# Retention in other PSUM banks, its last head in another order, a norm spread over two projections, and constant products of TensorE at four stage changes

## The diff under test

The v tiles go to banks 6, 7, 0, 1, and gate, attention and output product to banks 2, 3, 0, 1. The last head attends directly behind its v, then comes its gate with the mean inside, and the variance and the turn move to the first half of head 2's output product; its mean and variance are now taken from sums that GpSimd makes, as for the other heads. `keep_warm` multiplies constants into bank 7 (nobody reads the result): 1 matmul ahead of the column sums, 2 ahead of the turn and 5 behind it, at the norms of f0, S5, f1 and f3. Half of the steps of f2's norm in the context half move from the input projection to the output projection.

```diff
-        def norm_sum(e, n, b):
-
+        def keep_warm(e, n):
+
+            claim(e, 7)
+            for _ in range(n):
+                e.matmul(BK[7][:, 0:256], con("ident"), cst[:, 0:256], start=True, stop=True)
+            bank[7] = None
+
+        def norm_sum(e, n, b, warm=False):
+
+            if warm:
+                keep_warm(e, 1)
             claim(e, b)
             bank[b] = (act, ("root", n.tag))
             w = con("one1024")[:, 0:1]
...
-        def norm_turn(e, n, b, last=None):
-
+        def norm_turn(e, n, b, last=None, warm=False):
+
+            if warm:
+                keep_warm(e, 2)
             e.wait_ge(*vec.of(("rs", n.tag)))
             spread(e, b, n.st, n.nt).then_inc(*pe.up(("turned", n.tag)))
             assert n.b == b
             bank[b] = (vec, last or ("xs", n.tag, 7))
+            if warm:
+                keep_warm(e, 5)
...
+        VB, GB = [6, 7, 0, 1], [2, 3, 0, 1]
...
                 for q in gemm_tok(e, ("v", h), w_ret(h) + 4, 4, lambda k, tt: HH[:, k, tt * 128:tt * 128 + 128],
-                                  lambda k, tt: HL[:, k, tt * 128:tt * 128 + 128], xw, [0, 1, 2, 3], lambda tt: (act, ("vv", h, tt))):
+                                  lambda k, tt: HL[:, k, tt * 128:tt * 128 + 128], xw, VB, lambda tt: (act, ("vv", h, tt))):
...
             def gate(h):
-                run(gemm(e, ("g", h), w_ret(h) + 8, 4, 8, hh, hl, xw, L, [0, 1, 2, 3], lambda m: (act, ("sg", h, m))))
+                return gemm(e, ("g", h), w_ret(h) + 8, 4, 8, hh, hl, xw, L, GB, lambda m: (act, ("sg", h, m)))
...
                 for j in range(4):
-                    claim(e, j)
+                    claim(e, GB[j])
                     e.wait_ge(*act.of(("vv", h, 3)))
                     for mt in range(4):
                         e.wait_ge(*vec.of(("st", h, mt)))
-                        mm = e.matmul(BK[j][:, mt * 128:L], r.vv[:, mt, j * 128:j * 128 + 128], r.St[:, mt, :L - 128 * mt],
+                        mm = e.matmul(BK[GB[j]][:, mt * 128:L], r.vv[:, mt, j * 128:j * 128 + 128], r.St[:, mt, :L - 128 * mt],
                                       start=(mt == 0), stop=(mt == 3))
                     mm.then_inc(*pe.up(("o", h, j)))
-                    bank[j] = (act, ("O", h, j))
+                    bank[GB[j]] = (act, ("O", h, j))
...
             def mean(h):
                 claim(e, 4)
-                if h < 3:
-                    e.wait_ge(*pool.of(("osum", h, 3)))
-                    e.matmul(BK[4][:, :], con("one512"), ssq[:, :], start=True, stop=True).then_inc(*pe.up(("mean", h)))
-                else:
-                    for j in range(4):
-                        e.wait_ge(*act.of(("O", h, j)))
-                        mm = e.matmul(BK[4][:, :], con("one512"), r.O[:, j, :], start=(j == 0), stop=(j == 3))
-                    mm.then_inc(*pe.up(("mean", h)))
+                e.wait_ge(*pool.of(("osum", h, 3)))
+                e.matmul(BK[4][:, :], con("one512"), ssq[:, :], start=True, stop=True).then_inc(*pe.up(("mean", h)))
                 bank[4] = (vec, ("oc", h, 3))
 
             def var(h):
                 claim(e, 5)
-                w = con("one512")[:, 0:1]
-                if h < 3:
-                    e.wait_ge(*pool.of(("vsum", h, 3)))
-                    token_sums(e, 5, ssq, w, True, True).then_inc(*pe.up(("var", h)))
-                else:
-                    for j in range(4):
-                        e.wait_ge(*act.of(("osq", h, j)))
-                        token_sums(e, 5, pr[j % 2], w, j == 0, j == 3).then_inc(*pe.up(("var3", j), *([("var", h)] if j == 3 else [])))
+                e.wait_ge(*pool.of(("vsum", h, 3)))
+                token_sums(e, 5, ssq, con("one512")[:, 0:1], True, True).then_inc(*pe.up(("var", h)))
                 bank[5] = (act, ("oroot", h))
...
                 return gemm(e, ("out", h), w_ret_out(h), 8, 4, lambda k: r.oh[:, k, :], lambda k: r.ol[:, k, :],
-                            lambda e, k: e.wait_ge(*vec.of(("ol", h, k))), L, [0, 1, 2, 3], lambda m: (vec, ("x", ("out", h), m)))
+                            lambda e, k: e.wait_ge(*vec.of(("ol", h, k))), L, GB, lambda m: (vec, ("x", ("out", h), m)))
...
-            gate(1)
+            run(gate(1))
             attend(1)
             qkv(2, lambda: mean(1), lambda: var(1), lambda: turned(1))
             run(out(1))
-            gate(2)
+            run(gate(2))
             attend(2)
             qkv(3, lambda: mean(2), lambda: var(2), lambda: turned(2))
-            gate(3)
             attend(3)
-            for m in out(2):
+            for m in gate(3):
                 if m == 1:
                     mean(3)
-                if m == 5:
+            for m in out(2):
+                if m == 0:
                     var(3)
-            turned(3)
+                if m == 3:
+                    turned(3)
             run(out(3))
             end(pe, "ret")
...
-                    e.activation(r.vv[:, tt, :], BK[tt][:, :], ACT.Copy).then_inc(*act.up(("vv", h, tt)))
-
-            def gate(h):
+                    e.activation(r.vv[:, tt, :], BK[VB[tt]][:, :], ACT.Copy).then_inc(*act.up(("vv", h, tt)))
+
+            def gate(h, beside=lambda m: None):
...
                 for m in range(4):
                     hi(e, last_unit(("g", h), m, 8) + 2)
+                    beside(m)
                     e.wait_ge(*pe.of((("g", h), m)))
                     if h:
                         e.wait_ge(*vec.of(("ol", h - 1, m)))
-                    e.activation(r.sg[:, m, :], BK[m][:, :], ACT.Silu).then_inc(*act.up(("sg", h, m)))
+                    e.activation(r.sg[:, m, :], BK[GB[m]][:, :], ACT.Silu).then_inc(*act.up(("sg", h, m)))
...
-                    if h < 3 and j == 0:
+                    if j == 0:
                         e.wait_ge(*pe.of(("mean", h)))
                         e.activation(ssq[:, :], r.O[:, 0, :], ACT.Square).then_inc(*act.up(("osq", h, 0)))
                         continue
-                    if h < 3 and j == 3:
+                    if j == 3:
                         e.wait_ge(*pool.of(("vsum", h, 1)))
-                    if h == 3 and j >= 2:
-                        e.wait_ge(*pe.of(("var3", j - 2)))
                     e.activation(pr[j % 2][:, :], r.O[:, j, :], ACT.Square).then_inc(*act.up(("osq", h, j)))
...
                 if h < 2:
                     out(h)
-                gate(h + 1)
+                    gate(h + 1)
                 attend(h + 1)
-            hi(e, last_unit(("out", 2), 1, 4) + 2)
-            squares(3)
-            hi(e, last_unit(("out", 2), 5, 4) + 2)
+            gate(3, lambda m: squares(3) if m == 2 else None)
+            hi(e, last_unit(("out", 2), 0, 4) + 2)
             root(3)
             out(2)
             high(3, base[("out", 3)])
...
                 for m in range(8):
                     lo(e, last_unit(("out", h), m, 4) + 2)
-                    add_to(e, ("out", h), m, m % 4, X, L, 0, 2)
+                    add_to(e, ("out", h), m, GB[m % 4], X, L, 0, 2)
...
-            for m in range(2):
+            for m in range(4):
+                lo(e, last_unit(("g", 3), m, 8) + 2)
+                if m == 2:
+                    centred(3)
+            for m in range(8):
                 lo(e, last_unit(("out", 2), m, 4) + 2)
-                add_to(e, ("out", 2), m, m % 4, X, L, 0, 2)
-            centred(3)
-            for m in range(2, 6):
-                lo(e, last_unit(("out", 2), m, 4) + 2)
-                add_to(e, ("out", 2), m, m % 4, X, L, 0, 2)
-            for m in range(6, 8):
-                lo(e, last_unit(("out", 2), m, 4) + 2)
-                add_to(e, ("out", 2), m, m % 4, X, L, 0, 2)
-                if m == 6:
+                add_to(e, ("out", 2), m, GB[m % 4], X, L, 0, 2)
+                if m == 1:
                     inverse(3)
             gated(3, base[("out", 3)])
...
-            for h in range(3):
+            for h in range(4):
...
-            norm_sum(e, n_s5, 5)
-            norm_turn(e, n_s5, 5)
+            norm_sum(e, n_s5, 5, True)
+            norm_turn(e, n_s5, 5, None, True)
...
         CONTEXT = {3: (0,), 5: (1, 2, 3), 6: (4, 5, 6), 7: (7, 8, 9)}
         EARLY = {0: (0,), 3: (1,), 4: (2, 3), 5: (4, 5), 6: (6, 7), 7: (8, 9)}
+        SPREAD_IN = {0: (0,), 4: (1,), 5: (2,), 6: (3,), 7: (4,)}
+        SPREAD_OUT = {1: (5,), 2: (6,), 3: (7,), 4: (8,), 5: (9,)}
...
-            norm_sum(e, n_f0, 5)
-            norm_turn(e, n_f0, 5)
+            norm_sum(e, n_f0, 5, True)
+            norm_turn(e, n_f0, 5, None, True)
...
-            norm_sum(e, n_f1, 5)
-            norm_turn(e, n_f1, 5)
+            norm_sum(e, n_f1, 5, True)
+            norm_turn(e, n_f1, 5, None, True)
...
-            norm_sum(e, n_f3, 5)
-            norm_turn(e, n_f3, 5)
+            norm_sum(e, n_f3, 5, True)
+            norm_turn(e, n_f3, 5, None, True)
...
-            even_act(e, v_c, "e", lambda e, m: [norm_step_act(e, n_f2, 6, i) for i in EARLY.get(m, ())])
```

(29 more changed lines are left out.)

## The computation

```python
# first block, layer 0; rms_norm over the 1,024 features
h = rms_norm(x) * (1.0 + sc1) + sh1
q, k, v, g = ...                      # 4 heads: q, k of 256, v and g of 512 columns each
q, k = rotary(q, pos), rotary(k, pos)
o = retention(q, k, v)                # per head: (q k^T * decay) v
y = (group_norm(o) * silu(g)) @ w_out # mean and variance over a head's 512 columns
x = x + g1 * y
x = x + g2 * conv_ffn(rms_norm(x) * (1.0 + sc2) + sh2, ...)
# layer 1: s5_mixer, conv_ffn; then a final rms_norm
# second block, layer 0: the even mixer, on the 512 tokens and then on 256 context tokens
x   = x   + g1  * even_mixer(modulate(x, ...), ...)
ctx = ctx + cg1 * even_mixer(modulate(ctx, ...), ...)
x   = x   + g2  * conv_ffn_2(modulate(x, ...), ...)
# layer 1: neighbourhood attention, conv_ffn_2
```

## Baseline

| what | before |
|---|---|
| median of 3 executions | 3098.82 us (3096.73 to 3102.41) |
| the profiled execution | 3094.08 us, span 3092.3 us |
| TensorE busy | 2954.3 us (96%) |
| VectorE busy | 1803.3 us (58%) |
| ScalarE busy | 1100.4 us (36%) |
| GpSimd busy | 399.9 us (13%) |
| mean granted clock of TensorE | 0.971 |

### Profiler output for the unedited kernel

How to read it: one execution, slowest core, us unless ns; L and a number is a source line. 1 busy time by engine, 2 the same in 40 slices (tenths; PEclk the granted TensorE clock), 3 DMA queues, 4 the chain that set the end, 5 groups by cost and what they waited for, 6 DMA issues and landing times. The chain is left out here.

```text
span 3092.3 us, 37685 instructions
## 1 busy us (share of the span) xinstructions
PE 2954.3 (96%) x15108; PEld 2457.2 (79%) x15108; DVE 1803.3 (58%) x2518; ACT 1100.4 (36%) x1569; POOL 399.9 (13%) x384
## 2 busy tenths in 40 slices
PE   5999998999999999999999999999999999999999
PEld 4777776788888878888768787888998887778887
DVE  7355445866556566766545488664774436554443
ACT  3222234323333333323423332334553436542322
POOL 0000001376671100000001000000000102100000
PEclk9999998999999999999989899999999999999999
DMA  6443322355557555554324356553563431123332
GB/s 263 130 143 109 102 96 83 118 173 178 170 184 244 185 165 157 156 151 141 118 62 122 110 174 190 187 184 111 162 186 108 141 97 57 31 85 101 96 96 82
DMA packets 123312, 421.01 MB, mean 136 GB/s; under 512 B 21521, under 2 KB 21521, under 8 KB 122369
## 3 DMA queue, kind: packets, MB, share of 16 engines
q1 hardware_dynamic: 102096, 369.67, 38.7%
q0 software_dynamic: 11056, 41.95, 4.1%
q10 hardware_dynamic: 9984, 6.97, 0.7%
HBM read 401.31 MB, written 19.86 MB: 136 GB/s over the span
## 5 line engine op out<-in xcount | busy, mean ns | idle before, releaser
L121 DVE TENSOR_TENSOR wl<-raw,wh 128x1024 fp32r<-128x1024 f32 x506 | 658.2, 1301 | 582.3 <-ACT wh L118 560.8
L112 PE MATMUL bk<-HH,wh 128*128 128x512 f32 x2176 | 862.4, 396 | 23.0 <-DVE HL L133 13.4
L112 PE MATMUL bk<-HL,wh 128*128 128x512 f32 x2176 | 855.6, 393 | 0.0
L112 PE MATMUL bk<-HH,wl 128*128 128x512 f32 x2176 | 854.8, 393 | 0.0
L118 ACT ACTIVATE wh<-raw 128x1024 fp32r<-128x1024 f32 x506 | 531.0, 1050 | 436.3 <-PE bk L112 429.1
L112 PEld LDWEIGHTS bk<-HH,wh 128*128 128x128 f32 x2176 | 414.2, 190 | 116.7 <-DVE HL L133 15.5
L112 PEld LDWEIGHTS bk<-HH,wl 128*128 128x128 f32 x2176 | 413.8, 190 | 87.8
L112 PEld LDWEIGHTS bk<-HL,wh 128*128 128x128 f32 x2176 | 414.4, 190 | 85.7 <-issue 0.7
L124 DVE CUSTOM_DVE_ANT_0 ttr<-ar,cB 128x1024 f32<-128x1024 f32 x240 | 309.1, 1288 | 2.2
L112 PE MATMUL bk<-gh,wh 128*128 128x512 f32 x704 | 275.3, 391 | 6.1 <-DVE glE L121 5.5
L112 PE MATMUL bk<-gh,wl 128*128 128x512 f32 x704 | 274.6, 390 | 0.0
(11 more groups left out here) (303 smaller groups left out, 3896.3 us busy)
## 6 DMA issues: line engine op xcount, KB each, us to landing
raw<-in_wts_dram SPq DMA_DIRECT2D x506, 512.0 KB, 3.6
ar<-in_ada_dram SPq DMA_DIRECT2D x176, 512.0 KB, 4.3
first<-in_ada_dram SPq DMA_DIRECT2D x16, 512.0 KB, 15.3
F_d<-CA POOLq DMA_DIRECT2D x8, 512.0 KB, 5.2
E_d<-stg POOLq DMA_DIRECT2D x16, 256.0 KB, 5.1
M_d<-K_d POOLq DMA_DIRECT2D x8, 512.0 KB, 10.4
EB<-E_d POOLq DMA_DIRECT2D x8, 512.0 KB, 6.0
EB<-M_d POOLq DMA_DIRECT2D x8, 512.0 KB, 7.4
```

Source lines behind the costliest of these rows:

```text
L112: return Nothing() if self.e is None else self.e.matmul(*a, **k)
L121: return Nothing() if self.e is None else self.e.tensor_tensor(*a, **k)
```

## On the chip

New time over old: 0.9853, so faster.

The changed kernel takes 3051.76 us (median of 4 executions, 3049.14 to 3059.13) against 3097.78 us before (also a median of 4; the one further up is of 3): the ratio is 0.9853, 95% interval 0.9831 to 0.9875. The profiled execution took 3049.14 us, its span is 3047.3 us, and TensorE's mean granted clock, as the two profiles give it, rose from 0.971 to 0.979. In both profiles that clock changes between two values, 1.00 and 0.50: in the kernel before the matmuls of 512 columns took 0.63 us each where it was 0.50 (465.3 to 468.7 us) and 0.39 us each where it was 1.00 (from 469.6 us). The busy time does not tell the two apart: from 464.69 to 469.10 us, at 0.50, TensorE was busy for all 4.41 us.

The account below looks back on a forecast made before the run. The prediction took TensorE, busy 96% of the span, to bound the kernel. Its terms, 19 + 4 + 5 + 4 + 3 = 35 us, gave 3064 us, 8 times in 10 between 3050 and 3079 us.

Parts of the forecast that it names:

- The waits at the banks: Retention, v and gate: TensorE's waits for VectorE's rotation (13.9 us) and ScalarE's copies of v (5.8 us) go, about 19 us.
- The clock behind those waits: Retention: after such gaps the clock lies low for a while; an estimated 4 us comes back from that.
- The last head: Last head's statistics: with GpSimd summing first, the mean falls from 3.59 to 1.02 us, the variance alike; 5 us.
- the first term: PSUM banks of the retention: about 19 us of TensorE's waits go, and 4 us of low clock after them.
- the chain behind head 2's output product: Last head: its chain there stays, since VectorE still takes it up after the last sum; no gain claimed.
- The constant products: Four stage changes: nearly all inside idle time, about 2 us each if they hold the clock; 4 us taken over four.
- The context half: Context half: 5.6 us of TensorE waiting for ScalarE, whose steps move later; 3 us taken.

## Review

### Why the prediction was right in direction and short in size

The forecast was 3064 us (3050 to 3079), a gain of 35 us; measured were 3051.76 us, 46 us less than before: inside the range, near its lower end. **The main cause is the retention's PSUM banks**, for which TensorE no longer waits: with the new banks alone the kernel took 3068.24 us against 3098.6 us (ratio 0.9896, 0.9878 to 0.9915), 26 to 38 us of the gain. The forecast fell 11 us short for the larger part because it costed a wait by its length and left out, or put too low, the work at half the clock (0.50) behind it: by about 4.8 us at the banks, 2 us at the last head and 1.9 us in the context half. (The lead below is how much earlier than in the kernel before the same instruction starts.)

- *The waits at the banks* were forecast to vanish, 13.9 us for the rotation of k and 5.8 us for the copies of v. They did: neither is among the waits of the changed kernel, and with the banks alone nothing came back further on. The place was partly wrong: of the three waits for copies of v only one (1.2 us) stood ahead of a gate, the other two (2.3 us each) ahead of the output product of the head before, which takes the same banks. Both lists are needed: with only v moved the kernel took 3082.13 us, since the product behind v then waited 8.8 us for v's copies instead of 5.8 us.
- *The clock behind those waits* was put at 4 us, without a sum behind it; this is the first mis-sized term. With the banks alone the lead in the last gate is 28.5 us, of which 13.9 + 5.8 = 19.7 us were waits, so about 8.8 us were TensorE at half the clock behind them. The granted clock agrees: up to there it was at 0.50 for 17.1 us in the kernel before (6.8 us at head 0, whose wait was 5.0 us, and 3.4 us each at the waits of 3.0 us of heads 1 and 3 and at one of 2.3 us for v's copies) and for none with the new banks. Constant products in the gaps of v alone, the waits left as they were, raised the granted clock of the four v to 1.00 and cut them from 110.00 to 104.67 us: 5.3 us of it shown by itself. Together the waits, of 1.2 to 5.0 us, cost about half as much again as their length (8.8 us for 19.7 us), but not each: one of 3.0 us, at head 2, cost almost nothing more (clock 1.00).
- *The last head* was put at 5 us, from its mean (3.59 to 1.02 us) and a variance "alike". The stretch gave 9.4 us in the trace, among it the 1.2 us at the last gate that the first term counts already, less a new wait of 0.8 us; the order with GpSimd's sums alone gave about 8 us (5 to 12, ratio 0.9973). The forecast had the sums right (the variance went from 4.01 to 0.95 us, so 5.6 us for both), but left out the wait for the sum of X that followed the variance (1.55 us) and the half clock there. The granted clock was 0.50 from 462.3 to 469.1 us: it fell while the variance's products of one output column were still running, ahead of the wait, and the matmuls behind the wait ran 4.4 us at 0.50, which cost about 2 us. The forecast that the chain behind head 2's output product stays was right: the wait for the last head's low halves was 7.9 us in four and is 8.8 us in four.
- *The constant products* were put at 4 us and gave about that: with them alone the ratio is 0.9985 (1 to 8 us) and the lead grew by 4.7 us over the four changes, with the granted clock in the stretches of the four changes at 0.81 to 1.00 where it had been 0.71 to 0.80. They filled the idle time and bought back only a part of the clock, as forecast. At f3 in the changed kernel they gave nothing: the products ahead of the turn delayed it (the lead fell from 44.9 to 43.7 us), and the better clock behind it only made that good (44.9 us again).
- *The context half* was put at 3 us, about half of the one visible wait of 5.6 us. It gave 8.0 us in the trace and about 8 us alone (ratio 0.9974). What was wrong here: about half of the wait was expected to stay, for which the forecast gave no reason. But ScalarE was paced by pairs of steps, the second waiting 1.39 us for VectorE, at 3.96 us per tile; one step per tile costs 2.88 us and fits beside TensorE's work, so the whole wait went, and with it 1.9 us of the low clock behind it (0.50 from 1704.8 to 1711.6 us before, 1.00 over the same products in the changed kernel), less 1.8 us that the later steps cost at the start of f2.

The four parts alone come to 32 + 8 + 8 + 5 = 53 us by their ratios and to 30.4 + 5.7 + 9.9 + 2.5 = 48.5 us by their medians, against 46 us together; within the intervals they add up. Of the 4.6 us of lead that are lost between the context half's v and f3's turn, 1.8 us go where the FFN f2 begins (48.3 to 46.5 us), and 1.9 us go there too with the spread steps alone (6.7 to 4.8 us): TensorE's waits for the squares of the context, `ctm`, are 4.4 us in both kernels against 3.6 us before, since ScalarE now makes the later steps among them (a tile there takes it 3.35 us instead of 3.12 us), and the clock behind those waits is at 0.50 for 6.8 us in both instead of 3.4 us. The products ahead of f3's turn take 1.3 us; what took the last 1.5 us stays open.

### What to carry to other kernels

A short wait of the engine that bounds the kernel can cost its length and then the low clock behind it, here together about half as much again (8.8 us for 19.7 us of waits), so rotate PSUM banks such that a stage begins in the banks whose readers are longest done, and look at the next stage too: moving one list of banks gave 17 us where both gave 32 us. Where a side job is spread beside a pipeline, count steps per tile against the tile's time on TensorE; here a pair of steps with a hand-over between engines set the pace although neither engine looked full (ScalarE and VectorE were each busy 2.6 us of a tile's 3.96 us). Constant products in an idle gap held the clock here, at 1.00 in the four gaps of v and only in part at the four norms (0.81 to 1.00, against 0.71 to 0.80 without them), and were worth a little over one microsecond per gap; removing the gap was worth more, 20.5 us against 5.3 us in v. Sums with a single output column count as work in the busy time (4.01 us for the last head's variance before), but the granted clock fell to 0.50 while or just after they ran, at the last head (from 462.3 us in the kernel before) and at f0 (from 474.3 us in the changed one).

### What the runs showed that was not expected

The S5 stage has two lengths in profiles of the same code there. TensorE's timeline at its products with 64 columns, in the kernel before:

```profile
994.60 7.31 PE L112 MATMUL bk<-Ux,EB 128*64 128x64 f32 x96 [3.51 <-DVE zr L121]
```

and with the banks alone, which changes nothing in this stage:

```profile
967.21 10.70 PE L112 MATMUL bk<-Ux,EB 128*64 128x64 f32 x96 [4.03 <-DVE rs L121]
```

The same 96 records took 7.31 us or 10.70 us, and with the products behind them about 8 us of lead were lost in that profiled execution, all at the low clock (0.50 from 965.9 to 989.7 us with the banks alone): after an idle of 2.6 to 4.7 us the 96 records took 10.2 to 10.7 us, at a granted clock of 0.50 to 0.55 although TensorE was busy, and in other profiles, after 3.5 to 4.3 us, 7.1 to 8.0 us, at 0.69 to 0.81. It was so in four of the six experiments' profiles and neither in the kernel before nor in the changed one, so single profiles can differ by 6 to 9 us for this alone, and small parts have to be judged by their repeated times. What decides it stays open.

Of the four waits of 3 to 5 us inside v in the kernel before, three were followed by the low clock (0.88 over the v of head 0, behind 5.0 us, and 0.94 over those of heads 1 and 3, behind 3.0 us) and one (head 2, 3.0 us, clock 1.00) was not; the length of a wait alone did not decide it. In two other profiles with the same code there, one with only the last head changed and one with only the spread steps, all four were, and the four v took 114.39 and 112.69 us instead of 110.00 us. So the price of the clock behind the same waits differs by several microseconds from one execution to the next, and the 6.5 us and 8.8 us above belong to one profile.
